# First sequence of a hybrid decoder layer: gate and up blocks cast from HBM to HBM during attention, output and down weights cast and stored in more, later transfers

**Trace summary.** One profiled execution on the slowest core, in us unless ns is written; L12 is line 12 of the kernel. 1 busy time (PEld: TensorE's weight loads), 2 busy tenths in 40 slices (PEclk: granted clock), 3 DMA queues, 4 the chain that ended last, 5 costly groups with the idle time before them and its releaser, 6 DMA issues.

```text
span 4376.5 us, 82989 instructions; the slowest of 8 cores (4359.9 to 4376.5 us)
## 1 busy us (share of the span) xinstructions
PE 4119.7 (94%) x27576; PEld 2042.6 (47%) x27576; DVE 1871.3 (43%) x4205; ACT 1641.1 (37%) x2117; POOL 1132.9 (26%) x1440
## 2 busy tenths in 40 slices
PE   5799999899989999999999999999998999999999
PEld 2355544344445554444444555444444455544444
DVE  2345644141444564423254554433234466443414
ACT  2456662101146675211125566420113566732010
POOL 3453323110244332100024442201013433310101
PEclk8899999999999999999999999999999999999999
DMA  9764338962444442543344544344343544244321
GB/s 164 166 159 139 117 93 187 219 154 75 140 127 134 139 123 76 169 128 101 92 139 131 144 116 120 105 157 121 92 115 114 155 127 125 81 130 159 101 78 68
DMA packets 394939, 555.98 MB, mean 127 GB/s; under 512 B 170848, under 2 KB 218208, under 8 KB 392992
## 3 DMA queue, kind: packets, MB, share of 16 engines
q1 hardware_dynamic: 359984, 491.99, 37.1%
q0 software_dynamic: 34544, 58.69, 9.0%
HBM read 450.83 MB, written 99.14 MB: 126 GB/s over the span
## 4 chain that ended last, share of the span: by engine, by line
PE 82%; DMA 5%; SPq 4%; issue 3%; ACT 3%; DVE 1%; POOL 1%; ACTq 0%; DVEq 0%; POOLq 0%
PE bpair L1637 41%; PE bpair L1685 14%; PE bpair L1671 5%; PE bpair L1801 5%; PE bpair L1663 4%; PE bpair L1778 3%; ACT pt L1827 3%; DMA wring<-wblk 2%; PE bpair L1772 2%; PE bpair L1766 2%; PE bpair L1644 1%; PE bpair L1756 1%; PE bpair L1774 1%; DMA wring<-wblk_b 1%; SPq L1593 1%
## 5 line engine op out<-in xcount | busy, mean ns | idle before, releaser
L1637 PE MATMUL bpair<-xT,wring 128*128 128x512 bf16 x9344 | 2139.4, 381 | 113.5 <-DVE t L2047 38.9
L1637 PEld LDWEIGHTS bpair<-xT,wring 128*128 128x128 bf16 x9344 | 900.4, 98 | 1213.9 <-issue 196.2
L1827 ACT ACTIVATE pt<-bpair 128x1024 bf16<-128x1024 f32 x1012 | 1012.9, 1024 | 447.0 <-PE bpair L1778 115.3
L1895 ACT ACTIVATE t<-bpair 128x512 f32<-128x512 f32 x352 | 210.2, 597 | 1332.2 <-PE bpair L1637 1332.1
L1685 PE MATMUL bpair<-Wd,actv 128*128 128x512 bf16 x2816 | 616.6, 379 | 0.9 <-DVE row L1988 0.9
L2019 DVE TENSOR_TENSOR actv<-t,bpair 128x512 bf16<-128x512 f32 x352 | 241.7, 687 | 861.9 <-PE bpair L1637 861.6
L1685 PEld LDWEIGHTS bpair<-Wd,actv 128*128 128x128 bf16 x2816 | 275.5, 98 | 333.4 <-issue 1.4
L1801 PEld LDWEIGHTS bpair<-V,pt 128*128 128x128 bf16 x7584 | 323.6, 98 | 214.9 <-issue 119.9
L1801 PE MATMUL bpair<-V,pt 128*128 128x65 bf16 x7584 | 372.8, 194 | 46.0 <-ACT pt L1827 40.9
L1979 DVE SCALAR_TENSOR_TENSOR t<-t,bpair 128x512 f32<-128x512 f32 x256 | 176.0, 687 | 387.1 <-PE bpair L1663 376.4
L1988 DVE SCALAR_TENSOR_TENSOR row<-row,bpair 128x512 f32<-128x512 f32 x256 | 175.3, 685 | 382.4 <-PE bpair L1685 268.2
(11 more groups left out here) (129 smaller groups left out, 3275.6 us busy)
## 6 DMA issues: line engine op xcount, KB each, us to landing
wring<-wblk_b SPq DMA_DIRECT2D x828, 256.0 KB, 2.8
row<-x SPq DMA_DIRECT2D x64, 512.0 KB, 3.9
h_rows<-row SPq DMA_DIRECT2D x64, 512.0 KB, 3.8
row<-h_rows SPq DMA_DIRECT2D x64, 512.0 KB, 3.7
out<-row SPq DMA_DIRECT2D x64, 512.0 KB, 2.8
wring<-wblk POOLq DMA_DIRECT2D x92, 256.0 KB, 6.8
wblk_b<-wring SPq DMA_DIRECT2D x79, 256.0 KB, 5.7
Wd<-wd_b SPq DMA_DIRECT2D x33, 512.0 KB, 4.0
```

Source lines behind the costliest of these rows:

```text
L1637: i = t.matmul(bank, w[0][:, c, :], self.xT[:, c, tc * 512:(tc + 1) * 512], start=c == 0, stop=c == 7)
L1827: a.activation(out=self.pt[self.slot(sq, i, n, 3)][:], in_=self.pair[i % 2][:], func=AF.Exp, scale=0.125).then_inc(s["a_exp"].handle, s["a ...
L1895: a.activation(out=self.tslot(sq, tj)[:, tc, :], in_=self.bank[self.plan.bank["gu", p, hc, tc, 0]], func=AF.Silu).then_inc(s["a_silu"].han ...
```

**Starting point.**

| | before |
|---|---|
| time, median of 3 runs | 4381.55 us (4378.38 to 4382.95) |
| profiled execution: span of the slowest core | 4376.5 us |
| spans of the 8 cores | 4359.9 to 4376.5 us |
| TensorE (PE) busy | 4119.7 us, 94% of the span |
| DVE, ACT, POOL busy | 43%, 37%, 26% |
| chain that ended last | PE 82%, DMA 5%, SPq 4% |
| DMA moved | 555.98 MB, mean 127 GB/s |
| TensorE waiting for wring<-wblk, whole span | 37.9 us in 13 waits |
| the same, 640 to 880 us | 21.7 us in 11 waits, longest 7.9 |

**Task.**

```python
m  = token_mixer(x)                      # sliding-window attention || sparse attention, w_in, w_proj, w_out
h  = LayerNorm(ALPHA * x + m)
x' = LayerNorm(ALPHA * h + SwiGLU(h))
# SwiGLU: f = (silu(h @ w_gate) * (h @ w_up)) @ w_down      FFN_HIDDEN = 2816
# token_mixer ends in y @ w_out (1024 x 1024)
```

**Change tried.** Blocks from `W_G` on (gate and up) are neither cast into the ring nor stored from it. A new step `keepgu` casts each of the 44 once, from `wblk` to `wblk_b`, both in HBM, on GpSimd's queue; the steps are spread evenly between the ends of attention blocks 2 and 7 of the first sequence. All loads of those blocks wait for all 44 casts. The output weights are cast in eight pieces 10 us apart (in the planner's time) in place of one, and their store is placed at +90 us, not +20. The down weights' casts are placed 10 us apart, not 6; their one store becomes eleven, placed from +120 us on, each after the last cast.

```diff
@@ use(): which uses of a block are cast into the ring, and which stored
-        early = block < W_GM
-        self.w_cast.append(uses == 1 or early and uses == 2)
-        self.w_store.append(uses == 2 if early else uses == 1)
+        early, channel = block < W_GM, block >= W_G
+        self.w_cast.append(not channel and (uses == 1 or early and uses == 2))
+        self.w_store.append(not channel and uses == (2 if early else 1))
@@ finish_tables()
         t = ended["S", self.bounds[1]]
         for i in range(8):
             self.push("sp", t + 10.0 * i, "wout", i)
-        self.push("pool", t, "wout")
-        self.push("sp", t + 20.0, "wsout")
+            self.push("pool", t + 10.0 * i, "wout", i)
+        self.push("sp", t + 90.0, "wsout")
+        t0, t1 = ended["S", self.bounds[2]], ended["S", self.bounds[7]]
+        for i in range(2 * NHC):
+            self.push("pool", t0 + (t1 - t0) * i / (2 * NHC), "keepgu", (W_G, W_U)[i % 2] + i // 2)
         t = ended["c2", 15, 1]
         for i in range(11):
             self.push("sp", t + 8.0 * i, "wd", i)
-            self.push("pool", t + 12.0 * i / 2, "wd", i)
-            self.push("sp", t + 12.0 * i / 2 + 9.0, "wsd", i)
+            self.push("pool", t + 10.0 * i, "wd", i)
+            self.push("sp", t + 120.0 + 8.0 * i, "wsd", i)
@@ pool_step(): "wout", in pieces, and the new step
-                g.dma_start(out=self.Wout[:], in_=dr["wout"]).then_inc(
+                i = step[1]
+                g.dma_start(out=self.Wout[:, i:i + 1, :], in_=dr["wout"][:, i:i + 1, :]).then_inc(
+        elif k == "keepgu":
+            if sq == 0:
+                b = step[1]
+                g.dma_start(out=dr["wblk_b"][b], in_=dr["wblk"][b]).then_inc(
+                    s["d_keep_gu"].handle, s["d_keep_gu"].mark("all", by=16))
@@ sp_step(): a block's load, the first "w1" load of a later sequence, the down store
+                elif blk >= W_G:
+                    sp.wait_ge(s["d_keep_gu"], s["d_keep_gu"].at("all"))
@@
+                sp.wait_ge(s["d_store"], s["d_store"].at("wd"))
@@
-                if i == 10:
-                    sp.wait_ge(s["d_cast_wd"], s["d_cast_wd"].at(sq, i))
-                    q.dma_start(out=dr["wd_b"], in_=self.Wd[:]).then_inc(s["d_store"].handle, s["d_store"].mark("wd", by=16))
+                sp.wait_ge(s["d_cast_wd"], s["d_cast_wd"].at(sq, 10))
+                q.dma_start(out=dr["wd_b"][:, 2 * i:2 * i + 2, :], in_=self.Wd[:, 2 * i:2 * i + 2, :]).then_inc(
+                    s["d_store"].handle, s["d_store"].mark("wd", by=16))
```

More of the change, by code:

```diff
@@ L997 @@
         "d_const_sp", "d_const_pool", "d_w1k", "d_w1v", "d_wv", "d_wout", "d_wd", "d_eblk", "d_ln", "d_store",
-        "d_keep_w1k", "d_keep_w1v", "d_keep_wv", "d_keep_kc", "d_keep_vc", "d_mask",
+        "d_keep_w1k", "d_keep_w1v", "d_keep_wv", "d_keep_kc", "d_keep_vc", "d_keep_gu", "d_mask",
         "d_cast_w1k", "d_cast_w1v", "d_cast_wv", "d_cast_wout", "d_cast_wd",
```

**After the run.** The kernel now needs 0.69% more time.

The changed kernel takes 4411.5 us (median of three runs, 4410.9 to 4412.0) against 4380.35 us for the kernel before on the same chip: ratio 1.0069, 95% interval 1.0055 to 1.0083. It is slower by about 30 us. The forecast was 4355 us.

What follows compares the result with a forecast made beforehand. The prediction took TensorE, busy 94% of the span, to bound the kernel. Its terms summed as 4381.5 - 25 + 2 - 8 + 6 = 4356 us; it predicted 4355 us, range 4336 to 4370 us.

Steps and rivals of the forecast that it cites:

- What bounds the kernel: Whole kernel: TensorE bounds it, busy 94% of the span, so a transfer matters only where TensorE waits for it.
- Attention isn't DMA-bound, so 77 us of added DMA work inside it cost 6 us: Attention, first sequence: the 44 HBM-to-HBM casts take 77 us of all engines at DMA share 0.41; 6 us charged.
- strongest way to slower: Attention: each of 44 casts holds back query and key staging about 1.2 us, 53 us for 33 won; slower, chance 0.04.
- The pass gets back 25 us, the burst of the down weights costs 2: First sequence's first gate/up pass: 25 us won by moving 44 casts out; the down weights' burst costs loads perhaps 2 us.
- What the 26 us were put down to: First gate/up pass: 124 missing matmuls, 26 us, laid to gate/up block casts sharing GpSimd's queue with down-weight casts.
- The output weights: Single output-weight cast, issued at 151.8 us: eight pieces and a later store remove most of TensorE's 11.7 us wait; 8 us won.

**Why the prediction was wrong.**

**The main cause.** The change is slower because the 44 HBM-to-HBM casts of the gate and up blocks, put under attention, cost TensorE about 40 us there, while the change's two gains bring 20 us: 12 at the output weights and 8 in the first gate/up pass. Attention went from 364.8 to 410.1 us (mean of the cores). With those casts undone and the rest of the change kept it took 368.1 us, and the kernel ran at 0.9943 of the time before (0.9925 to 0.9961); with those casts alone added to the kernel before it took 401.4 us, and the kernel ran at 1.0084 (1.0062 to 1.0106). So the casts cost 37 us alone and 42 beside the rest; the other 3 us or more come from the output weights' later pieces and store.

**What bounds the kernel: right.** TensorE bounds it, and its waits, with the lower clock behind them, moved the time: of the 45.3 us lost in attention 33.6 are idle time.

**"Attention isn't DMA-bound, so 77 us of added DMA work inside it cost 6 us": the step that failed.** The work itself was sized well: 16 packets of 1.65 us a cast are 73 us of all 16 engines for the 44. Its price was not. The argument took the DMA share (0.41) and TensorE's idle time (20 us in 300) as proof of room. Both are averages. What TensorE needs in attention comes by short transfers that SyncE issues one after another. With the casts TensorE waited 16.7 us for rows, where it had waited none, and 18.8 us for blocks of the ring, where it had waited 0.9. For a row the chain is this: a finished row is stored, its buffer is loaded anew, VectorE adds to it, and then TensorE may go on. In one such place SyncE's issues took 2.2 to 3.4 us where they had taken 0.65 to 1.3, the row store was issued late, and TensorE stood 9 us. On one core the medians from issue to landing rose from 3.1 to 4.4 us for the row store and from 2.9 to 3.9 us for a ring load. The price is 0.84 us a cast alone and 0.95 beside the rest (37 and 42 us over 44). The forecast's strongest way to slower had 1.2 us a cast and a chance of 4 in 100. Its size was near and its path was not: it named the query and key staging, and TensorE had no wait for a staged query or key to land in this stretch. Its sum was off as well: 4381.5 + 53 - 33 is 4401.5 us and not 4395.

**What in the casts costs.** The packets' length is a large part. A cast moves its 256 KB in 16 packets of 16 KB, 1.65 us each on the mean, while the casts into the ring go in packets of 2 KB and 0.22 us. SyncE's issues in attention, about 340 of them, took 190 us in all before and 243.5 us with the casts. With the same casts in packets of 2 KB they took 204.5 us, TensorE's waits for rows fell from 16.7 to 3.2 us, and half of the loss in attention went (365 us before, 409 changed, 387 so, cores of one die). The waits for ring blocks mostly stayed (14.8 us), and a row store landed no sooner (5.1 us in the median, 4.8 in the changed kernel). The traces thus point to SyncE's slower issues as what the long packets cost; why the ring's blocks still come late with short ones is open. The kernel's time with short packets, 1.0042 (1.0011 to 1.0074), doesn't separate clearly from the changed kernel's. GpSimd's 24 us of issuing is an unlikely cause: TensorE's waits that GpSimd ended are 0.4 us before and after. With 11 casts in place of 44 attention took 414.0 us, but there the packets were 32 KB long, so that run shows no more than that fewer issues don't help when the packets grow.

The Trainium skill, page "DMA: Bandwidth & Descriptors", section "Queues, rings and completion order", says that each DMA engine takes turns between the queues that have work, one packet at a time. Whether its packets are the profile's isn't shown here. If they are, a transfer of SyncE waits out a packet of the cast on each engine; the trace agrees in that shorter packets took the waits for rows from 16.7 to 3.2 us, and not in that the row store landed no sooner. The same page, section "Issuing engines are not separate DMA queues", says that transfers of all issuing engines run on the same 16 DMA engines and interleave; the later landings on SyncE's queue agree, though the casts were issued by GpSimd.

**"The pass gets back 25 us, the burst of the down weights costs 2": the 25 us are there, the 2 us were wrong.** The pass gained 7.6 us. The 25 us exist: with the down weights' casts made to wait for TensorE's progress, and so about 7 us apart, the pass took 167.5 us, 27 under before, and TensorE did the 859 matmuls of the second sequence. But without that pacing the eleven casts came within 9.5 us. A row store issued among them took 23.5 us, SyncE stood in order at the load behind it, and TensorE waited 15.8 us for the ring. The burst cost 19 us, not 2. The forecast named the burst, priced it by the ring's loads, and overlooked the row store that stands ahead of them in SyncE's order.

**What the 26 us were put down to: mostly wrong.** The forecast blamed the casts of gate and up blocks for the pass's loss. With these casts left in the pass, but the output and down weights cast and stored as in the change, the pass still fell from 194.4 to 173.3 us. Moving only the down weights' store out of it gave 12 us in the trace (time ratio 0.9987, 0.9972 to 1.0001). So 21 of 27 us are to be had without touching the gate and up blocks, and moving them was worth about 6 us in the pass (173.3 to 167.5), for 37 to 42 us in attention.

**The output weights: right, a little small.** 8 us forecast, 12 measured; SyncE's issue that took 8.4 us takes 1.3, and TensorE's wait of 11.7 us is gone.

**The term that was left out.** The down weights' eleven stores now run in the down stage and the start of the second pass, which is 3.7 us longer, and 6 us longer in the two kernels whose pass ran at 173.3 and 167.5 us. With those casts alone added, and the one store kept, it stayed at 302.2 us. The sum of the measured terms, -12.4 + 45.3 - 7.6 + 3.7, is +29.0 us, the stretches between add 1.7, and the times show +30.

**What to carry to other kernels.**

Before moving bulk transfers under a calm-looking stretch, look for the chains of short transfers in it: which engine issues them in order, how long its issues take, and how much they may slip before TensorE starves; the mean DMA share doesn't tell. Look at the length of the bulk transfer's packets too. Taking work off a queue also takes off the pacing that it gave to what stands behind it, so give the rest a wait of its own (one wait on TensorE's progress was worth 19 us here). And when two streams load a busy stage, take each out alone: here the smaller, one-off down weights held 21 of the 27 us, and the kernel without the HBM-to-HBM casts was the fastest, 25 us under the kernel before.

**What the runs showed of the hardware.**

- A cast from HBM to HBM of a contiguous 256 KB block went in 16 packets of 16 KB, 1.65 us each on the mean, beside 16 of 4 bytes; four blocks in one cast gave packets of 32 KB and 3.05 us; casts from HBM into the ring go in packets of 2 KB and 0.22 us (core 1). In this view from 492 to 508 us, with one such cast, 16 packets of 1461 are 8 KB or longer:

```profile
DMA packets 1461, 2.10 MB, mean 131 GB/s; under 512 B 1053, under 2 KB 1053, under 8 KB 1445
q0 software_dynamic: 32, 0.26, 12.8%
```

- Walked so that rows don't merge, the same 13.90 MB took 7632 packets for 3152, in 27.7% of the engines' time for 25.2%.
- Casts on GpSimd's queue lengthened the time that SyncE needed to issue on its own: 243.5 us for 344 issues, 190.0 for 336 without the casts, 204.5 for 342 with casts in packets of 2 KB. One issue of two `stA<-Kwa` took 3.37 us for 1.23 us.
- A quarter as many casts of four times the bytes, in packets twice as long, cost attention about the same (414.0 against 410.1 us).
- One store of 512 KB issued among eleven unpaced casts of 512 KB took 23.5 us to land, against a median of 3.1 us in attention of the kernel before.
